# Splitting an expert selection: dense tokens first, the other tokens' selection spread over the dense loop

**Trace summary.** The page is one execution under the profiler, slowest core; times in us unless marked ns, Lnnn a source line. Parts: engine busy times, 40 slices in busy tenths (PEclk is TensorE's granted clock), DMA queues, the critical chain, the costliest instruction groups (busy, mean ns, idle before and its releaser), DMA issues. The chain is left out here.

```text
span 5418.2 us, 54079 instructions
## 1 busy us (share of the span) xinstructions
PE 4347.1 (80%) x19446; PEld 3117.7 (58%) x19446; DVE 3108.2 (57%) x6781; ACT 968.4 (18%) x1968; POOL 1981.3 (37%) x1564
## 2 busy tenths in 40 slices
PE   6976688929888888886886999856928988888887
PEld 5464456726556555554564888735726655555554
DVE  1325621887676677775119333253698666767775
ACT  1113200124111111111013222110105111111111
POOL 0001410221666666661004333120120666666663
PEclk9987688969999999998797898657969999999999
DMA  2321032124999999995110000112203999999998
GB/s 89 87 73 33 1 99 82 40 66 152 400 409 409 409 409 409 409 407 198 47 61 8 1 1 1 22 41 84 70 14 109 379 409 409 409 409 409 409 409 312
DMA packets 426412, 1109.88 MB, mean 205 GB/s; under 512 B 71421, under 2 KB 178654, under 8 KB 425687
## 3 DMA queue, kind: packets, MB, share of 16 engines
q0 software_dynamic: 184320, 671.17, 31.2%
q1 hardware_dynamic: 241830, 435.31, 22.8%
HBM read 1062.95 MB, written 46.08 MB: 205 GB/s over the span
## 5 line engine op out<-in xcount | busy, mean ns | idle before, releaser
L627 POOL DMA_INDIRECT gg_ug<-in_peer_u,g_idx x320 | 401.0, 1253 | 378.6 <-DVE gg_act_in L733 308.6
L627 POOL DMA_INDIRECT fg_ug<-in_peer_u,f_idx x320 | 395.4, 1236 | 385.6 <-DVE fg_act_in L733 314.5
L870 PE MATMUL gg_hid<-g_hT,gg_uT 128*128 128x256 f32 x2048 | 487.0, 394 | 0.0
L870 PE MATMUL fg_hid<-f_hT,fg_uT 128*128 128x256 f32 x2048 | 484.6, 392 | 0.0
L879 PE MATMUL fg_out<-fg_dv,fg_gl 128*128 128x512 f32 x1024 | 467.6, 600 | 19.5 <-DVE fg_gl L721 19.4
L879 PE MATMUL gg_out<-gg_dv,gg_gl 128*128 128x512 f32 x1024 | 464.9, 597 | 18.0 <-DVE gg_gl L721 18.0
L751 DVE SCALAR_TENSOR_TENSOR gg_xacc<-gg_vg,gg_wgt,gg_xacc 128x1024 f32<-128x1024 f32 x320 | 411.9, 1287 | 98.8 <-DMA gg_vg<-in_peer_v,g_idx 91.1
L751 DVE SCALAR_TENSOR_TENSOR fg_xacc<-fg_vg,fg_wgt,fg_xacc 128x1024 f32<-128x1024 f32 x320 | 411.9, 1287 | 95.6 <-DMA fg_vg<-in_peer_v,f_idx 85.7
L733 DVE CUSTOM_DVE_ANT_0 gg_ug<-gg_ug,gg_px 128x1024 f32<-128x1024 f32 x320 | 391.1, 1225 | 78.7 <-DMA gg_ug<-in_peer_u,g_idx 78.0
L733 DVE CUSTOM_DVE_ANT_0 fg_ug<-fg_ug,fg_px 128x1024 f32<-128x1024 f32 x320 | 391.1, 1225 | 67.6 <-DMA fg_ug<-in_peer_u,f_idx 66.9
L870 PEld LDWEIGHTS gg_hid<-g_hT,gg_uT 128*128 128x128 f32 x2048 | 397.5, 199 | 53.3 <-issue 0.5
(11 more groups left out here) (586 smaller groups left out, 7175.1 us busy)
## 6 DMA issues: line engine op xcount, KB each, us to landing
fg_du<-in_peer_u SPq DMA_DIRECT2D x128, 512.0 KB, 9.0
fg_dv<-in_peer_v SPq DMA_DIRECT2D x128, 512.0 KB, 6.8
gg_du<-in_peer_u SPq DMA_DIRECT2D x128, 512.0 KB, 9.0
gg_dv<-in_peer_v SPq DMA_DIRECT2D x128, 512.0 KB, 6.8
awg_wt<-in_mix_w_out SPq DMA_DIRECT2D x4, 2048.0 KB, 8.6
fs_wt<-in_peer_w_q SPq DMA_DIRECT2D x8, 1024.0 KB, 5.5
scratch_gates<-fg_late SPq DMA_DIRECT2D x32, 256.0 KB, 2.6
fg_gates<-scratch_gates SPq DMA_DIRECT2D x16, 512.0 KB, 9.0
```

The source lines that it names most:

```text
L627: pool.indirect_dma_start(out=ug[:, n % NSLOT, :], out_offset=None, in_=u_rows, in_offset=bass.IndirectOffsetOnAxis(ap=index(n), axis=0)). ...
L870: last = pe.matmul(hid[:, b % 2, 0:DTOK], uT[:, b % 2, k, :], hT[:, k, DT0:DT0 + DTOK], start=(k == 0), stop=(k == KD - 1))
```

**Old kernel.**

| what | value |
| --- | --- |
| device time, median of three executions | 5416.57 us (5409.72 to 5416.65) |
| span of the profiled execution | 5418.2 us, 54079 instructions |
| TensorE busy | 4347.1 us (80%) |
| VectorE busy | 3108.2 us (57%) |
| ScalarE busy | 968.4 us (18%) |
| GpSimd busy | 1981.3 us (37%) |
| moved by DMA | 1109.88 MB, mean 205 GB/s |

**Reference program.**

```python
q = (xb @ w_q).reshape(blk, PEER_HEADS, 2, PEER_HALF)
s = jnp.einsum('thcd,hcnd->thcn', q, sub_keys).astype(jnp.float32)
s_top, i_top = lax.top_k(s, PEER_TOPK)
cand_s = (s_top[:, :, 0, :, None] + s_top[:, :, 1, None, :]).reshape(blk, PEER_HEADS, -1)
cand_e = (i_top[:, :, 0, :, None] * N_KEYS + i_top[:, :, 1, None, :]).reshape(blk, PEER_HEADS, -1)
best_s, best_pos = lax.top_k(cand_s, PEER_TOPK)
expert = jnp.take_along_axis(cand_e, best_pos, axis=-1)
gate = jax.nn.softmax(best_s, axis=-1)
act = jax.nn.gelu(jnp.einsum('td,thkd->thk', xb, u[expert]).astype(jnp.float32), approximate=False)
return jnp.einsum('thk,thkd->td', (gate * act).astype(xb.dtype), v[expert])
```

**Patch.** The two stages become one, `peer_experts`. The columns of `hT` are reordered: sparse tokens first, then the dense ones. The selection of the dense tokens runs first, for all heads. The queries and scores of the sparse tokens are computed beside it for the first half of each key and during the building of the gates for the second half, and are kept in SBUF. Their selection on VectorE is cut into 16 parts a head; those of the first head stand between the one-hots, those of the other seven between the blocks of the dense loop. The product with the found places, done by GpSimd before for all tokens, is done by VectorE for the sparse ones. The sparse units are taken head by head rather than tile by tile. Two of the eight pieces of the gates stay in SBUF and six pass through DRAM (before: four and four). The transposes of the sparse tokens to rows (`px`) come after the gates. Several SBUF buffers share space.

```diff
-UNITS = [(i, h) for i in range(GTILES) for h in range(PH)] + [(PACK, h) for h in range(1, PH, 2)]
+COL_OF = [0, P, STOK, STOK + P, GTILES * P]
+SROWS = [0, 1, PACK]
+UNITS = [(r, h) for h in range(PH) for r in range(GTILES + h % 2)]
-NQ = QBLK // QI
+NQ = 2
+NLATE = NBLK // QI - NQ
+NPART = 16
+SB0 = 0
+def parts_at():
+    at, last = {}, -1
+    for h in range(PH):
+        if h:
+            hi = [b for b in range(NBLK) if first_set(h) - 10 in steps_of(b)][0]
+            lo = max(last + 1, hi - NPART + 1)
+            for p in range(NPART):
+                at.setdefault(lo + (hi - lo + 1) * p // NPART, []).append((h, p))
+            last = hi
+    return at
+
+def part_token(t):
+    p = (t - 32) // 12
+    return p if t >= 32 and t % 12 == 8 and p < NPART else None
...
         # GpSimd
+                for h in range(PH):
+                    for a in range(2):
+                        pool.wait_ge(hit_done, 2 * h + a + 1)
+                        pool.tensor_tensor(hit[:, a, 0:2, :, :], hit[:, a, 0:2, :, :],
+                                           bc(itopf[:, h % 2, 0:2, a, None, :], [P, 2, TOPK, TOPK]), ALU.mult
+                                           ).then_inc(look_done, 1)
+                pool.wait_ge(scs_done, 2 * PH)
                 for n in range(NSET + LAG):
                     if n < NSET:
+                        if n % TOPK == 0 and UNITS[n // TOPK][0] == 0:
+                            pool.wait_ge(idx_done, UNITS[n // TOPK][1] + 1)
...
         # VectorE
+                def sparse_part(h, p):
+                    nt = GTILES + h % 2
+                    if p == 0:
+                        dve.wait_ge(ss_done, PH + h + 1)
+                        first_tops(nt, s)
...
+                    elif p in (12, 13):
+                        a = p - 12
+                        own(dve.tensor_tensor(hit[:, a, 0:nt, :, :], hit[:, a, 0:nt, :, :],
+                                              bc(itopf[:, 0, 0:nt, a, None, :], [P, nt, TOPK, TOPK]), ALU.mult))
...
                 def one_hots():
+                        if part_token(t) is not None:
+                            sparse_part(0, part_token(t))
...
+                for h in range(PH):
+                    dense_select(h)
+                dense_finish(PH - 1)
                 dve.wait_ge(ev_done, DTILES)
                 one_hots()
...
                 for b in range(NBLK):
                     product(b)
+                    for h, p in at.get(b, []):
+                        sparse_part(h, p)
                     for n in steps_of(b):
                         step(n)
...
         # TensorE
+                for h in range(PH):
+                    dense_queries(h)
+                    if h == 0:
+                        keys()
+                        dense_scores(0)
+                        sparse_queries(0, (0, 1))
+                    else:
+                        sparse_scores(h - 1)
+                        sparse_queries(h, (0, 1))
+                        dense_scores(h)
+                sparse_scores(PH - 1)
+                pe.wait_ge(gate_done, PH)
...
+                turn_rows(0)
+                for j in range(NGB):
+                    if j % 8 == 0:
+                        sparse_queries(PH + j // 8, (0,))
+                    if j % 8 == 2:
+                        sparse_queries(PH + j // 8, (1,))
+                    if j % 8 == 5:
+                        sparse_scores(PH + j // 8)
+                    build(j)
+                for r in range(3):
+                    t0, m = COL_OF[SROWS[r]], TILES[SROWS[r]][1]
                     for c in range(2):
-                        turn(DTILES + 2 * r + c, m, [hT[:, 4 * c + k, t0:t0 + m] for k in range(4)])
-                turn_rows(0)
-                build()
+                        turn(PX0 + 2 * r + c, m, [hT[:, 4 * c + k, t0:t0 + m] for k in range(4)])
+                pe.wait_ge(ss_done, 2 * PH)
+                pe.wait_ge(qd_done, 2 * PH)
                 for b in range(NBLK):
```

More of the change, by code:

```diff
@@ L84, in bc, with norm_transposed @@
     return ap.to_broadcast(shape)
-def norm_transposed(nc, name, x_dram, gain_cols, hT, ident):
+def norm_transposed(nc, name, x_dram, gain_cols, hT, ident, cols=None):
+    cols = cols or [t0 for t0, m in TILES]
     with Phase(nc, name) as ph:
@@ L540, with turns_done, first_set, peer_experts @@
 QI = 16
-NQ = QBLK // QI
-TB0 = DTILES + 2 * (GTILES + 1)
+NQ = 2
+NLATE = NBLK // QI - NQ
+NPART = 16
+SB0 = 0
+GATE0 = DTILES + 2
+PX0 = GATE0 + NGB
 def turn_batch(b):
-    return TB0 + 2 * b + NGB * (b >= 1)
-GATE0 = TB0 + 2
+    return DTILES if b == 0 else PX0 + 4 + 2 * b
+def turns_done(b):
+    return DTILES + 2 if b == 0 else DTILES + 2 + 2 * (GTILES + 1) + 2 * b
 def steps_of(b):
-    total = NSET + LAG
-    return range(b * total // NBLK, (b + 1) * total // NBLK)
+    total, n = NSET + LAG, NBLK - SB0
+    return range((b - SB0) * total // n, (b - SB0 + 1) * total // n) if b >= SB0 else range(0)
+def first_set(h):
+    return TOPK * UNITS.index((0, h))
+def parts_at():
[11 more added lines that the diff above has]
+    return p if t >= 32 and t % 12 == 8 and p < NPART else None
 def uses(slot, layer):
     return layer * len(range(slot, NSET, NSLOT))
-def peer_hybrid(nc, name, layer, hT, sel, idx, u_rows, v_rows, u_tab, v_tab, x_dram, g_dram, ident, iota128, u_in, v_in):
+def peer_experts(nc, name, layer, hT, w_q, sub_keys, u_rows, v_rows, u_tab, v_tab, x_dram, g_dram, ident, iota128, iota16,
+                 u_in, v_in):
     nu = len(UNITS)
-    row_of = {i: n for n, i in enumerate([0, 1, PACK])}
-    first = {i: TOPK * min(n for n, u in enumerate(UNITS) if u[0] == i) for i in row_of}
+    first = [TOPK * min(n for n, u in enumerate(UNITS) if u[0] == r) for r in range(3)]
+    final = [TOPK * (max(n for n, u in enumerate(UNITS) if u[0] == r) + 1) for r in range(3)]
+    at = parts_at()
     with Phase(nc, name) as ph:
+        sel = ph.sb("sel", [P, 5, 3, PH, TOPK])
+        idx = ph.sb("idx", [P, 3, PH * TOPK], U32)
         gates = ph.sb("gates", [P, NQ, NTG, QI, TG])
-        late = ph.sb("late", [P, 2, NQ, QI, TG])
         px = ph.sb("px", [P, 3, D])
@@ L582, in peer_hybrid @@
         wgt = ph.sb("wgt", [P, 2, TOPK])
+        s_rest = ph.sb("s_rest", [P, 3, 2, P])
+        top = ph.sb("top", [P, 3, 2, TOPK])
+        itop = ph.sb("itop", [P, 3, 2, TOPK], U32)
+        itopf = ph.sb("itopf", [P, 2, 3, 2, TOPK])
+        cand = ph.sb("cand", [P, 3, NCAND])
+        c_rest = ph.sb("c_rest", [P, 3, NCAND])
+        best = ph.sb("best", [P, 3, TOPK])
+        pos = ph.sb("pos", [P, 3, TOPK], U32)
+        part = ph.sb("part", [P, 3, 3, TOPK], U32)
+        partf = ph.sb("partf", [P, 3, 3, TOPK])
+        rank = ph.sb("rank", [P, 2, 3, TOPK])
+        base = ph.sb("base", [P, 2, 3, TOPK])
+        hit = ph.sb("hit", [P, 2, 3, TOPK, TOPK])
+        off = ph.sb("off", [P, 3, TOPK])
+        ex = ph.sb("ex", [P, 3, TOPK])
+        gsum = ph.sb("gsum", [P, 3])
+        ginv = ph.sb("ginv", [P, 3])
         out = ph.ps("out", [P, DTILES, D])
@@ L585, in peer_hybrid @@
         hid = ph.ps("hid", [P, 2, 512])
+        ug, vg = rows[:, 0:NSLOT, :], rows[:, NSLOT:2 * NSLOT, :]
+        wt1 = rows[:, 0:PH, :].rearrange("p h (k n) -> p h k n", k=KD)
+        kin = rows[:, 6:8, :].rearrange("p a (k n) -> p (a k) n", k=KD)
+        keysT = rows[:, 8:10, :].rearrange("p a (k n) -> p (a k) n", k=KD)
+        wt0 = rows[:, 10:12, :].rearrange("p a (k n) -> p a k n", k=KD)
+        qT = xacc[:, 0, :].rearrange("p (b c t) -> p b c t", b=2, c=2)
+        s_sb = xacc[:, 1, :].rearrange("p (b i c n) -> p b i c n", b=2, i=2, c=2)
+        qTs = xacc[:, 2, 0:2 * STOK].rearrange("p (b t) -> p b t", b=2)
+        late = px[:, 0:2, :].rearrange("p a d -> p (a d)")[:, 0:2 * NLATE * QI * TG].rearrange(
+            "p (g q i t) -> p g q i t", g=2, q=NLATE, i=QI)
+        ohj = dv[:, 0, :].rearrange("p (s n) -> p s n", s=OHR)
+        ohi = dv[:, 1, :].rearrange("p (s n) -> p s n", s=OHR)
+        sc_d = out[:, 0, 0:512].rearrange("p (i c n) -> p i c n", i=2, c=2)
+        sc_s = out[:, 0, 512:512 + 3 * P].rearrange("p (i n) -> p i n", i=3)
+        acc_s = out[:, 1, :].rearrange("p (b t) -> p b t", b=2)
+        w0_in = [ph.sem("w0_in0"), ph.sem("w0_in1")]
+        w1_in = [ph.sem(f"w1_in{h}") for h in range(PH)]
+        k_in = ph.sem("k_in")
+        kt_quad = ph.sem("kt_quad")
+        ke_quad = ph.sem("ke_quad")
+        qd_mm = ph.sem("qd_mm")
+        qd_done = ph.sem("qd_done")
+        scd_done = ph.sem("scd_done")
+        sd_done = ph.sem("sd_done")
+        sd_used = ph.sem("sd_used")
+        sq_mm = ph.sem("sq_mm")
+        qs_done = ph.sem("qs_done")
+        scs_done = ph.sem("scs_done")
+        ss_done = ph.sem("ss_done")
+        rest_done = ph.sem("rest_done")
+        own_s = ph.sem("own_s")
+        off_done = ph.sem("off_done")
+        ex_done = ph.sem("ex_done")
+        hit_done = ph.sem("hit_done")
+        look_done = ph.sem("look_done")
```

(270 more changed lines are left out.)

383 lines of the change are left out of this document (96 added, 287 removed).

**After the run.** Faster: a run takes 3.1% less time than it did.

The changed kernel takes 5247.39 us in the median (5239.24 to 5257.82), against 5416.61 us before: a ratio of 0.9692, 95% interval 0.9678 to 0.9706, so 169 us less.

A forecast was written before the change was run, and what follows sets the result against it. It took VectorE to bound the selection and full DMA queues the dense loop; -88 + 13 + 10 + 8 + 10 + 15 = -32 us a layer, twice -64, gave 5350 us, range 5270 to 5430.

The forecast's parts named there:

- most of the moved work would be hidden: Dense loop: seven heads' selection, about 130 us of VectorE work a layer in 112 parts, mostly fits into VectorE's idle time.
- 15 us a layer for parts: Dense loop: charge for transfers that start late because of the moved selection work, 15 us a layer.
- strongest way to the other side: Dense loop: VectorE's waits form a ring, each part delays the next gather; +83 us a layer, 5583 us; slower given 0.17.
- Its reason: Dense loop: VectorE idles 111 us on gl and 68 on gathered rows, over 2 us a block against 1.2 us of parts.
- 10 us charged for two more gate pieces: Dense loop: two more gate pieces of 2.1 MB read in a loop full of DMA, about 10 us a layer.
- the first term: Selection: VectorE needs about 200 us, the dense tokens alone 112 us, so 88 us a layer leave the path.
- 112 us for the dense tokens alone: Selection after the change: eight heads at 14 us each take 112 us a layer.
- Its worry that TensorE would set the pace at 14 us a head: Dense selection: 16 dense and 8 sparse products with scores need some 14 us a head on TensorE, against VectorE's about 13.
- the one-hot stage, forecast at +23 us: One-hots: about 13 us for the first sparse head plus about 10 us for TensorE and ScalarE bursts, a layer.
- The 13 us for the first head's parts: One-hots: the first sparse head's selection adds about 13 us a layer, since VectorE has no idle time there.
- The 10 us for bursts: One-hots: TensorE and ScalarE bursts add about 10 us a layer.
- The transposes behind the gates: Behind the gates: transposes of the sparse tokens, now on the path, add about 8 us a layer.

**Why the prediction was right in its direction and wrong in its size.**

**Main cause.** Seven heads of the sparse tokens' selection, 122 us of VectorE work a layer, moved from a stage whose length VectorE set (busy 200.3 of 224.4 us) into a loop that moves 409 GB/s before and 408 after with a DMA share of 1.03 in its middle, and in which VectorE was idle for 376 of 1204.8 us. The selection ahead of the one-hots became 119.4 and 123.4 us shorter in the two layers, and what lies behind it, up to the end of the loop, became 33.1 and 36.1 us longer. With these parts all put into one block of the loop the kernel took 5485.14 us, 68 us more than before; spread over the blocks it takes 5247.39 us. With the parts left out of the loop altogether (the other heads then use the first head's places) it took 5240.61 us, so their cost there is small. Whether DMA alone sets the loop's time was not tried: TensorE waits 144.4 us for rows of u in the first loop with the parts, and only 15.8 us for VectorE, but is itself busy for 1058 of the loop's 1218.6 us. The Trainium skill, in "Perfetto Trace Analysis", section "Identifying Performance Opportunities", says of kernels with several regimes that "performance may be improved by interleaving those regimes"; this case agrees, with 238 us between the parts spread over the loop and all in one block. The Trainium skill, in the same page's section "Engine Utilization", puts the ceiling of one core that reads alone at about 435 GB/s; the 409 GB/s here lies below it.

**The forecast that most of the moved work would be hidden** held. It charged 15 us a layer for parts; the loop without them was 6.6 and 9.0 us shorter. Its strongest way to the other side, that every part delays the next gather and the 130 us are added in full, did not happen. Its reason, VectorE's idle time ahead of the dense activations and of gathered rows, held too: against the kernel without parts the first kind of wait is 69 and 48 us shorter in the two layers and the second 46 and 69. The 10 us charged for two more gate pieces are in line with the 7 to 8 us that remain without the parts, though the pieces were not varied by themselves. The loop grew by 13.8 and 17.4 us in place of 25.

**The step that failed** is the first term: "VectorE needs about 200 us" for the selection, from which a saving of 88 us a layer was worked out. It is 119 and 123 us. 200 us is what VectorE is busy; the stage lasted longer. The prediction took VectorE for busy about 97% of every stretch, with TensorE running dry. For VectorE that holds from 1000 to 1050 and from 1100 to 1150 us, though TensorE was busy 49.26 of 50 us in the first of these; from 950 to 1000 us VectorE was busy only 35.57 of 50 us. From its first maximum to the end the selection took 224.4 us (busy 200.29), since VectorE also waited 16.8 us for scores, 13.6 of it in one piece ahead of the second head, and 4.1 us for GpSimd. Ahead of that first maximum lay 26.2 us from the first query product, and 15.0 after the change. On the other side the forecast was close: 112 us for the dense tokens alone, measured 116.2 from the first maximum on. Its worry that TensorE would set the pace at 14 us a head was not borne out: from the second head on VectorE took 13.45 us from one head's first maximum to the next, and it waited for scores only 7.5 us in all, 1.9 of it ahead of the first maximum. So of the 31 us of the miss in the first layer 24 are waits and gaps of the old stage, which the forecast left out, and 11 are the shorter lead, less the 4 by which the dense selection was longer than forecast. The lines of this reading, from the kernel before (a window, and VectorE's waits from its first maximum to the end of the selection), and the last one from the kernel after:

```profile
950.00:1000.00 50.00, 50.00 (x230) 39.90 (x229) 35.57 (x216) 7.70 (x10) 5.58 (x2) 1.00 0.20 64
...
DVE fs_top L465 <- ACT fs_s_sb L407: 16.8, 2, 13.6
DVE f_sel L447 <- POOL fs_hit L431: 4.1, 2, 2.8
...
DVE fg_top L578 <- ACT fg_xacc L836: 7.5, 2, 5.6
```

**The second miss** is the one-hot stage, forecast at +23 us and measured at +5.2 and +4.4. The 13 us for the first head's parts were about right (VectorE works 15.3 us more). The 10 us for bursts did not come; instead a wait of 12.9 us fell to 2.0. Behind it ScalarE waited 11.6 us for the first gate stores to land, and these stood behind row loads issued just ahead of them: in the kernel before, with those loads moved behind the stores, VectorE's wait fell to 4.4 us. That kernel was no faster (5420.03 against 5417.27 us), so taking the wait away gained nothing where the loads went into the full loop.

**The transposes behind the gates** were forecast at 8 us and cost 14 (the stretch between one-hots and loop grew from 2.4 to 16.5 us). Of the 16.5 us between one-hots and loop ScalarE waited 9.2 us for the last gate store to land, since the transposed rows go into the store's buffer; DMA was full in that stretch (share 1.01) with gathers and row loads. What the transposes themselves take lies in the rest. So a wait about as long as the one that left the one-hots (12.9 to 2.0 us) stands behind them now; that the same gathers and loads cause it is likely but was not tried.

**What to carry to other kernels.**

Work that is spread in small pieces over a loop whose pace other resources set can cost a small part of its length: here 7 to 9 us a layer for 116 us of VectorE work. Compare the engine's idle time there with the work to be moved (376 us here, in front of other engines and of its own gathered rows alike), and look how long the other engines wait for it (TensorE 16 to 19 us here). The same work in one piece cost 111 to 114 us. When a stage is removed or halved, take its length from its first to its last instruction and not from the busy time of its busiest engine: waits and the lead at its start go as well. Transfers that were taken out of the way of a stage by pushing them into a loop full of DMA gained nothing here.

**What was not expected of the hardware.**

The mixer, the step between the two expert steps, from its first load to the first load of the step behind it, took 1261.2 us in the profile before, 1259.9 after, but 1275.7 and 1273.3 us with the parts in block 0 and with no parts. No edit touches the mixer. The added time is busy time of TensorE: 990.3 us after the change, 1008.5 and 1004.5 in these two, for the same 5824 matmul records, at a mean granted clock of 0.79 in place of 0.80. Why the clock differs is not shown. These 12 to 16 us are more than the 7 us by which the kernel without parts differs, so small differences were read from the loops and not from the spans.

While the parts ran in one block, TensorE's granted clock was 0.50 from 1250 to 1300 us, the lower of its two levels (1.2 GHz), TensorE having no matmul there; between 1330 and 1400 us, with matmuls again, it was 0.98.
